# A two-block transformer kernel in split fp32: mask in pieces, opening and second mixer reordered, odd chunks in 512 columns

### What does this kernel compute?

```python
# feed-forward, also with a factor 0.5 in the first block
h = rms_norm(x, g); x = x + (silu(h @ w_gate) * (h @ w_up)) @ w_down      # 1024 -> 2816 -> 1024
# odd mixer: 16 heads of 64 with a 2-d relative bias within a window of the grid
q, k, v = split(rms_norm(x, g) @ odd_w_qkv)
x = x + softmax(q @ k.T * 64**-0.5 + c_rel_bias[...] + mask) @ v @ odd_w_out
# second mixer: latent, differential and sliding-window attention side by side, 16 meta tokens in front
x = x + concat(mla_mixer(...), diff_mixer(...), swa_mixer(...)) @ w_out_2
...
return rms_norm(x, final_norm_2)
```

### What was edited?

In the opening, the first norm's squares are summed by ScalarE along the rows of `x` as loaded, and GpSimd takes the root from that; the split of one block moves behind the first hidden tile. The bias table is built after the second norm, and its mask is added in 56 pieces instead of two. In the odd mixer a chunk is two products per step, and VectorE scales and adds two halves. In the second mixer, splits, copies and small products change places. The last quarter of the output is stored from ScalarE's queue.

```diff
 # GpSimd
+                if j == 0:
+                    pool.wait_ge(row_squares, TT)
+                    chain(nc.gpsimd.tensor_scalar(mean_sq[:, c:c + TT], sq_sum[:, c:c + TT], 1.0 / D, EPS, ALU.mult, ALU.add))
+                    power(rstd[:, c:c + TT], mean_sq[:, c:c + TT]).then_inc(rstd_ready, 1)
+                    return
...
-                pool.wait_ge(x_turned, 4)
-                pool.wait_ge(consts_loaded, 16 * N_CONSTS)
+                pool.wait_ge(x_updated, 4 * INDEX[2] + 4)
...
-                    mask = const_of("near")[:, None, :].broadcast_to([P, 4 * n_rows, GRID_W])
-                    nc.gpsimd.tensor_tensor(rows, rows, mask, ALU.add).then_inc(near_masked, 1)
-                    pool.wait_ge(near_masked, g + 1)
+                    mask = const_of("near")[:, None, :].broadcast_to([P, 2, GRID_W])
+                    for r in range(0, 4 * n_rows, 2):
+                        nc.gpsimd.tensor_tensor(rows[:, r:r + 2], rows[:, r:r + 2], mask, ALU.add).then_inc(near_masked, 1)
+                    pool.wait_ge(near_masked, 2 * n_rows * (g + 1))
...
                 if step == ("norm", 0):
                     load_constants()
                     axial_tables()
+                    query_tables()
+                    rows_rstd(meta_squares, 1, META, RSTD_COL[META_NORM], meta_rstd)
+                if step == ("norm", 2):
                     near_table()
-                    rows_rstd(meta_squares, 1, META, RSTD_COL[META_NORM], meta_rstd)
 # ScalarE
                 if j == 0:
+                    c = RSTD_COL[0]
+                    for t in range(TT):
+                        act.wait_ge(x_loaded, 16 * TT)
+                        nc.scalar.activation(xn[:, t, :], x_rows[:, t, :], ACT.Square, accum_out=sq_sum[:, c + t:c + t + 1]).then_inc(row_squares, 1)
                     act.wait_ge(gain_ready, 1)
...
-                if j == 0:
-                    split_any(2)
-                    for b in range(4):
-                        nc.scalar.activation(x_sq[:, b, :], x_bank(b), ACT.Square).then_inc(squares, 1)
...
+                act.wait_ge(low_ready, 1)
+                act.dma_start(out[0, P:2 * P, 0:512], xn[:, 1, 0:512]).then_inc(low_stored, 16)
...
-                split_any(n0 + 5)
+                if n0:
+                    split_any(n0 + 5)
...
                 tanh(tile0, 0)
+                if not n0:
+                    split_any(n0 + 5)
...
+                    if j == 4:
+                        split(15)
                     if pair[0].diff:
                         copy_probs(pair[1])
                     else:
                         copy_probs(pair[0])
+                    if j == 6:
+                        for i in range(2):
+                            act.wait_ge(diff_turned, i + 1)
+                            nc.scalar.activation(out_pair("second", 3 + i)[:, 0:SEQ], y[:, diff_bank(i), 0:SEQ], ACT.Copy).then_inc(diff_hi, 1)
...
-                    if j < 4:
+                    if j < 3:
                         split(9 + 2 * j)
 # VectorE (second mixer: as ScalarE, and one copy of probabilities goes between two score units)
                 hidden_to_lo(tile0, 0)
+                if not n0:
+                    split_lo(n0 + 5, (n0 + 5) % RING)
...
                     if j + 1 < len(SECOND_PAIRS):
-                        for un in SECOND_PAIRS[j + 1]:
-                            scores(un)
-                    copy_second_probs(j)
+                        scores(SECOND_PAIRS[j + 1][0])
+                        if j in COPY_BETWEEN:
+                            copy_second_probs(j)
+                        scores(SECOND_PAIRS[j + 1][1])
+                    if j not in COPY_BETWEEN:
+                        copy_second_probs(j)
...
-                nc.vector.scalar_tensor_tensor(out=dst, in0=gu[:, c % 2, 1, 0:SEQ], scalar=HD ** -0.5 if c % 2 == 0 else 1.0,
-                                               in1=row6, op0=ALU.mult, op1=ALU.mult).then_inc(qk_ready, 1)
+                if c:
+                    dve.wait_ge(qk_ready, c)
+                chain(nc.vector.scalar_tensor_tensor(out=head_halves, in0=gu[:, c % 2, 1, :].rearrange("p (a c) -> p a c", a=2),
+                                                     scalar=HD ** -0.5 if c % 2 == 0 else 1.0,
+                                                     in1=row6[:, None, :].broadcast_to([P, 2, SEQ]), op0=ALU.mult, op1=ALU.mult))
+                nc.vector.tensor_tensor(dst, head_halves[:, 0, :], head_halves[:, 1, :], ALU.add).then_inc(qk_ready, 1)
...
-                    add_squares(j)
+                    if j > 0:
+                        add_squares(j)
 # TensorE
-                column_sums(j)
+                if j > 0:
+                    column_sums(j)
...
-                    hi, lo = act_t[:, k, 0:SEQ], act_t[:, k, SEQ:]
-                    for i, (part, rhs) in enumerate(((w_hi, hi), (w_hi, lo), (w_lo, hi))):
-                        ins = nc.tensor.matmul(gu[:, c % 2, 1, 0:SEQ], part[:, s, cols], rhs,
-                                               start=(k == 0 and i == 0), stop=(k == KT - 1 and i == 2))
+                    for i, (part, width) in enumerate(((w_lo, SEQ), (w_hi, 2 * SEQ)) if k == KT - 1 else ((w_hi, 2 * SEQ), (w_lo, SEQ))):
+                        ins = nc.tensor.matmul(gu[:, c % 2, 1, 0:width], part[:, s, cols], act_t[:, k, 0:width],
+                                               start=(k == 0 and i == 0), stop=(k == KT - 1 and i == 1))
...
-                    for step in {4: (0, 1, 2), 5: (6, 7, 8), 6: (10, 11, 12)}.get(j, ()):
+                    for step in {4: (0, 1, 2), 5: (6, 7), 6: (10, 11)}.get(j, ()):
                         latent(step)
...
                         second_scores(j + 1)
+                    for step in {5: (8,), 6: (12,)}.get(j, ()):
+                        latent(step)
                     second_turn(j)
```

More of the change, by code:

```diff
@@ L383, in raw_q @@
             return work[:, 0, E_RAW + SEQ * (c % 2):E_RAW + SEQ * (c % 2) + SEQ]
+        head_halves = work[:, 0, 1408:1920].rearrange("p (a c) -> p a c", a=2)
         def query_scale(un):
@@ L426, in build @@
         inner_squares, inner_added = sem("inner_squares"), sem("inner_added")
+        row_squares = sem("row_squares")
         sums_added, sums_made, mean_ready = sem("sums_added"), sem("sums_made"), sem("mean_ready")
-        last_squares, last_gained, low_ready, high_ready = sem("last_squares"), sem("last_gained"), sem("low_ready"), sem("high_ready")
+        last_squares, last_gained, low_ready, high_ready, low_stored = (
+            sem("last_squares"), sem("last_gained"), sem("low_ready"), sem("high_ready"), sem("low_stored"))
         rows_made, rows_copied, x_scaled = sem("rows_made"), sem("rows_copied"), sem("x_scaled")
@@ L484, in build @@
         BIASES = {"odd": (0, 16), "second": (16, N_BIAS)}
+        COPY_BETWEEN = (5, 8)
         META_PROB = {un.u: j % 2 for j, units in enumerate(SECOND_PAIRS) for un in units if not un.diff}
@@ L611, in _ @@
             sp.dma_start(out[0, P:2 * P, 512:1024], xn[:, 1, 512:1024]).then_inc(stored, 16)
-            sp.wait_ge(low_ready, 1)
-            sp.dma_start(out[0, P:2 * P, 0:512], xn[:, 1, 0:512]).then_inc(stored, 16)
-            sp.wait_ge(stored, 16 * 3)
+            sp.wait_ge(stored, 16 * 2)
+            sp.wait_ge(low_stored, 16)
         @block.gpsimd
@@ L644, in norm_rstd @@
                 i, c = INDEX[j], RSTD_COL[j]
+                if j == 0:
[3 more added lines that the diff above has]
+                    return
                 if j == 7:
                     sum_inner_squares()
-                pool.wait_ge(mean_ready, i + 1)
+                pool.wait_ge(mean_ready, i)
                 if j == 7:
@@ L783, in near_table, with query_tables @@
                     rows = near_rows.rearrange("p h r c -> p (h r) c")
-                    mask = const_of("near")[:, None, :].broadcast_to([P, 4 * n_rows, GRID_W])
-                    nc.gpsimd.tensor_tensor(rows, rows, mask, ALU.add).then_inc(near_masked, 1)
-                    pool.wait_ge(near_masked, g + 1)
+                    mask = const_of("near")[:, None, :].broadcast_to([P, 2, GRID_W])
+                    for r in range(0, 4 * n_rows, 2):
+                        nc.gpsimd.tensor_tensor(rows[:, r:r + 2], rows[:, r:r + 2], mask, ALU.add).then_inc(near_masked, 1)
+                    pool.wait_ge(near_masked, 2 * n_rows * (g + 1))
                     for i in range(2):
                         pool.dma_start(heads[i], halves_of[i]).then_inc(near_stored, 16)
-                pool.wait_ge(near_stored, 64)
+            def query_tables():
+                pool.wait_ge(x_turned, 4)
+                pool.wait_ge(row_squares, TT)
                 pool.dma_start(q_turned, a["const"][:, N_CONST:N_CONST + N_TURNED]).then_inc(q_table_loaded, 16)
@@ L1194, in second_mix @@
                         latent_copy(step)
[L1195 to L1198, removed]
                 for un in SECOND_PAIRS[-1]:
```

(30 more changed lines are left out.)

### Where does the old version spend its time?

One profiled execution on the slowest core, in us unless ns is written; L12 is line 12 of the kernel. 1 busy time (PEld: TensorE's weight loads), 2 busy tenths in 40 slices (PEclk: granted clock), 3 DMA queues, 4 the chain that ended last, 5 costly groups with the idle time before them and its releaser, 6 DMA issues.

```text
span 1302.6 us, 24400 instructions
## 1 busy us (share of the span) xinstructions
PE 1276.8 (98%) x8491; PEld 1139.2 (87%) x8491; DVE 996.7 (77%) x1864; ACT 733.9 (56%) x1327; POOL 128.8 (10%) x202
## 2 busy tenths in 40 slices
PE   7999999999999999999999999999999999999997
PEld 6989999789999998999989889999998968888886
DVE  6878778968877779777786769877776676877775
ACT  5545555766555556555565556555556554655553
POOL 3321002310000000000003202000005410000000
PEclk9999999999999999999999999999999999999999
DMA  9998655726766656666649537766657412666650
GB/s 262 267 248 267 188 186 149 174 78 197 211 185 186 192 162 197 191 192 187 185 144 260 178 102 233 214 186 192 190 156 175 141 46 81 198 191 189 183 175 33
DMA packets 295612, 233.57 MB, mean 179 GB/s; under 512 B 13180, under 2 KB 270532, under 8 KB 295552
## 3 DMA queue, kind: packets, MB, share of 16 engines
q1 hardware_dynamic: 288576, 214.07, 56.1%
q0 software_dynamic: 6688, 18.60, 5.8%
q10 hardware_dynamic: 288, 0.10, 0.0%
HBM read 229.79 MB, written 7.55 MB: 182 GB/s over the span
## 4 chain that ended last, share of the span: by engine, by line
PE 90%; DVE 4%; DMA 2%; ACT 2%; issue 1%; POOL 0%; POOLq 0%; ACTq 0%; DVEq 0%; SPq 0%
PE gu L2004 43%; PE y L2016 16%; PE y L2096 4%; PE gu L2385 4%; PE y L2058 3%; PE gu L2212 2%; PE y L2039 2%; PE gu L2181 2%; PE gu L2039 2%; DMA sb_w_raw<-in_ffn_w_gate 2%; PE gu L1971 1%; PE y L2423 1%; DVE sb_w_lo L1344 1%; PE gu L2400 1%; PE y L2412 1%
## 5 line engine op out<-in xcount | busy, mean ns | idle before, releaser
L2004 PE MATMUL gu<-sb_act_t,sb_w_hi 128*128 128x512 f32 x1680 | 589.2, 395 | 0.5 <-DVE sb_w_lo L1344 0.5
L1344 DVE TENSOR_TENSOR sb_w_lo<-sb_w_raw,sb_w_hi 128x1024 fp32r<-128x1024 f32 (+1 forms) x405 | 498.0, 1234 | 95.3 <-ACT sb_w_hi L900 89.3
L900 ACT ACTIVATE sb_w_hi<-sb_w_raw 128x1024 fp32r<-128x1024 f32 (+1 forms) x405 | 423.8, 1052 | 69.7 <-PE y L2016 30.9
L2004 PE MATMUL gu<-sb_act_t,sb_w_lo 128*128 128x256 f32 x1680 | 435.4, 280 | 0.0
L2004 PEld LDWEIGHTS gu<-sb_act_t,sb_w_hi 128*128 128x128 f32 x1680 | 308.1, 188 | 56.1 <-DVE sb_w_lo L1344 0.6
L2004 PEld LDWEIGHTS gu<-sb_act_t,sb_w_lo 128*128 128x128 f32 x1680 | 316.8, 189 | 14.9
L2016 PE MATMUL y<-sb_hid_t,sb_w_hi 128*128 128x256 f32 x1216 | 220.0, 281 | 3.1 <-DVE sb_hid_t L1498 3.1
L964 ACT ACTIVATE sb_work<-gu 128x256 f32<-128x256 f32 x220 | 83.7, 382 | 233.3 <-PE gu L2004 228.8
L2016 PEld LDWEIGHTS y<-sb_hid_t,sb_w_hi 128*128 128x128 f32 x1216 | 191.9, 189 | 6.8 <-DVE sb_w_lo L1344 3.4
L2016 PE MATMUL y<-sb_hid_t,sb_w_lo 128*128 128x256 f32 x608 | 170.9, 281 | 0.0
L1477 DVE TENSOR_TENSOR sb_work<-gu,sb_work 128x256 f32<-128x256 f32 x220 | 92.6, 423 | 95.9 <-ACT sb_work L964 95.8
(11 more groups left out here) (353 smaller groups left out, 1645.2 us busy)
## 6 DMA issues: line engine op xcount, KB each, us to landing
sb_w_raw<-in_ffn_w_gate SPq DMA_DIRECT2D x88, 512.0 KB, 3.9
sb_w_raw<-in_ffn_w_up SPq DMA_DIRECT2D x88, 512.0 KB, 3.9
sb_w_raw<-in_ffn_w_down SPq DMA_DIRECT2D x88, 512.0 KB, 3.8
sb_w_raw<-in_odd_w_qkv SPq DMA_DIRECT2D x24, 512.0 KB, 6.0
sb_w_raw<-in_w_gate SPq DMA_DIRECT2D x22, 512.0 KB, 3.9
sb_w_raw<-in_w_up SPq DMA_DIRECT2D x22, 512.0 KB, 3.9
sb_w_raw<-in_w_down SPq DMA_DIRECT2D x22, 512.0 KB, 3.6
sb_w_raw<-in_even_w_in SPq DMA_DIRECT2D x12, 512.0 KB, 3.8
```

What stands on the lines that cost most here:

```text
L900: nc.scalar.activation(w_hi[:, slot, 0:w], w_raw[:, slot, 0:w], ACT.Copy).then_inc(hi_done, 1)
L1344: nc.vector.tensor_tensor(w_lo[:, slot, 0:w], w_raw[:, slot, 0:w], w_hi[:, slot, 0:w].bitcast(F32), ALU.subtract).then_inc(lo_done, 1)
L2004: ins = nc.tensor.matmul(gu[:, b, w, 0:width], part[:, s, cols], act_t[:, k, 0:width], start=(k == 0 and i == 0), stop=(k == KT - 1 and i ...
```

### How fast was the old version?

| | |
|---|---|
| time, median of 3 runs | 1301.82 us (1301.63 to 1303.07) |
| profiled execution: time, span | 1304.67 us, 1302.6 us |
| granted TensorE clock, mean | 0.995 |
| busy share: PE, PEld, DVE, ACT, POOL | 98%, 87%, 77%, 56%, 10% |
| chain that ended last, by engine | PE 90%, DVE 4%, DMA 2%, ACT 2%, issue 1% |
| PE's longest waits, whole span | 6.2 us for the gain rows at the start, 3.1 for the hidden tile (L1498), 1.6 for turned probabilities (L1671) |

### What was expected?

TensorE, 98% busy, was taken to bound the kernel, so only its stalls and low-clock stretches could be won. Opening 3.8, odd mixer 0.6 and second mixer with store 2.2 sum to 6.6 us: 1295.2 us, likely between 1291 and 1299.

### Faster or slower?

The kernel needs nearly the same time, 0.25% less.

The changed kernel took 1298.50 us (median of 19 runs, 1296.16 to 1301.32); the kernel before took 1301.82 beside it (median of 19, 1297.98 to 1304.43). The ratio is 0.9975, with a 95% interval of 0.9965 to 0.9984: 3.3 us faster. The profiled execution took 1298.04 us with a span of 1296.1, against 1304.67 and 1302.6 before. So the traces differ by 6.5 us, twice as much as the medians: the execution before that was profiled is 2.9 us above its median.

The account below looks back on a forecast made before the run.

Parts of the forecast that it names:

- the opening: First norm: ScalarE's square sums let the second tile's split go 2.6 us earlier, 1.8 us of low clock returns; 3.8 us won.
- the odd mixer: 512+256 column products save 0.8 us over 128 steps; VectorE's added 13 us just fits its idle 13.0; 0.6 us won.
- the second mixer: Reordered split removes a 0.9 us wait before the copies; half of 2.3 us at the lower clock returns; 2.0 us.
- the last store: End of the kernel: the store issued by ScalarE wins 0.2 us, counted within the second mixer's 2.2.
- The strongest way to slower: Odd mixer: full VectorE falls 0.8 us behind TensorE in each of 14 chunks, 11 us, giving 1306; slower 0.04.

### Why was the prediction half right?

The forecast was 6.6 us faster, 1295.2 us, the sum of three gains: 3.8 in the opening, 0.6 in the odd mixer, 2.2 in the second mixer and the last store. Measured were 3.3 us, 1298.5. The direction was right and so were two of the three places; the odd mixer lost time, and the size was half. **The main cause is the bias table for the odd mixer, whose new place the sum put at nothing without a reason.** The change moves its building from the first feed-forward into the second, and there its transfers share the DMA engines with the weights: weight blocks landed after 11 us instead of 4.6, one after 17.24, and TensorE waited 2.7 us. With the building of the table left out, the changed kernel took 1295.09 us, 3.4 less than its median (2.6 by the ratios to the kernel before), that feed-forward fell from 188.9 to 185.7 us and the wait was gone. With only the additions of its mask left out and the transfers kept, that feed-forward still took 187.3 us and the wait was 1.0. The Trainium skill says in "DMA: Bandwidth & Descriptors", section "Issuing engines are not separate DMA queues", that transfers interleave on the same 16 DMA engines whichever engine started them. The trace agrees: GpSimd's transfers delayed those that SyncE had issued.

One thing stays open. The kernel before pays for the table too, in its first feed-forward, and no run measured it without the table. So what the table costs the changed kernel is measured; how much of the missing 3.3 us its move accounts for is not. The other two pieces that fell short are the opening, which kept 2.5 to 3.0 of its 3.8 us, and the odd mixer, which lost 1.0 where 0.6 was to be won; the second mixer won 1.1 more than forecast.

Step by step:

- *The opening, 3.8 us from VectorE's adds of squares and a low clock.* The mechanism held, but it was sized too large. The second tile's first product started at 17.29 us instead of 20.06 (2.8 us), the products after it ran at the full granted clock instead of 0.60 to 0.55 between 20 and 24 us, and the first down product came at 23.54 instead of 27.95, 4.4 us earlier. The next down products came only 3.0 earlier, at 33.30 instead of 36.34: TensorE had to wait for a weight block that took 10.27 us to land. The table has no part in this: they came at 33.66, behind a block of 10.48 us, with the table left out, and at 35.89, behind one of 12.14, with its mask left out. Against the kernel with only the table moved, the first feed-forward ended 2.5 us earlier (190.1 against 192.6). With the opening changed and the table left in the first feed-forward, all was lost: the kernel took 1304.5 us and was slower than before (ratio 1.0022), as TensorE ran ahead, met a weight block that took 17.14 us, and waited 6.5 us. Opening and table had to move together; the table moved alone gave nothing either (1303.0 us, ratio 1.0018).
- *The odd mixer, 0.6 us: VectorE's added work just fits its idle time.* This step failed, by sign. The products gained about what was forecast: the stage got 1.0 us longer with 1.9 us of new waits, so 0.9 was won on them (0.8 in the sum). VectorE's work per chunk grew from 0.42 to 1.11 us, about the 0.8 that was expected. But the sum of its idle time was the wrong measure. A wait arises at one place, where nothing covers it: the last key chunk has no query chunk behind it, so TensorE stands until VectorE has scaled (0.61) and added (0.43) its halves, 1.4 us, and once more for 0.5 near the start. With the odd mixer's part alone the stage took 118.6 us instead of 117.7 and the waits were the same 1.9.
- *The second mixer, 2.0 us: 0.9 from a wait and half of 2.3 for 20 products at the lower clock.* The size was too small, and the reason for its larger half was wrong, so that its right sign is in part luck. Those 20 products took 4.73 us before and 4.47 after, at a granted clock of 1.00 between 1040 and 1060 us. Only their first 0.5 us were at the lower clock before (0.50 from 1050 to 1051 us, 0.89 in the next, 1.00 from 1052 to 1055): both operands are plain float32, not the fp32r halves whose 0.120 us were laid beside them. The stage still got 3.3 us shorter (131.3 to 128.0, the same with the second mixer's order alone). TensorE's waits in it fell from 3.7 us (1.6, 0.9, 0.6 and 0.6) to 1.4 (0.6, 0.5 and 0.3), which is 2.3, though the 0.9 that was to go away only fell to 0.5; and the scores and turns just ahead of those products, where the clock really was low, went from 1.24 and 1.47 us to 0.90 and 0.81, which is 1.0. With 0.3 of the 20 products that makes 3.6, near the 3.3.
- *The last store, 0.2 us.* Nothing: from the last matmul's start to the end of the span it is 7.8 us before (1294.8 to 1302.6) and 7.9 after (1288.2 to 1296.1).
- *The strongest way to slower, VectorE falling behind by 0.8 us in each of 14 chunks.* It did not: two waits, not fourteen.

By stages the two traces give 7.7 us won in the first feed-forward, 3.1 lost in the second, 1.0 lost in the odd mixer and 3.3 won in the second mixer, 6.9 in all, near the 6.5 between the spans. The medians differ by 3.3. The first number is the loose one: three traces of kernels with the old opening and the old place of the table ended that stage at 197.8, 197.5 and 194.5 us, depending on whether TensorE waited (3.1, 2.6 or 0 us) for the weight block beside the table. Against the one without a wait the sum is 4.4 - 3.1 - 1.0 + 3.3 = 3.6 us; that this comes so near is in part luck, as the first down products of that execution came 1.6 us later than in the execution before (29.59 against 27.95). So the execution that the forecast was read from was one of the longer ones, and rows of a single execution can't tell that: its mean granted clock was 0.995, and of 35 more runs of that kernel the nine at 0.995 took 1304.23 to 1305.23 us, the thirteen at 0.998 or 0.999 1298.27 to 1300.78. How often the wait occurs, and what the slowest runs lose, was not traced.

### What carries over to other kernels?

When a change moves a piece of work, price it at its new place as well as at its old one: 5376 KB of transfers (7 of 256 KB and 8 of 448 KB), of which the forecast had no term, made the second feed-forward 2.1 and 3.1 us longer in two traces, and in the first one TensorE waited 0, 2.6 or 3.1 us beside them, 6.5 where it ran ahead. And a lead in the opening is worth only what the weight stream behind it allows. Idle time summed over a stage does not say that added work fits; look for the place where the next engine stands directly behind it, here the last turn of the loop. And before a slow stretch is put down to the clock, compare it with a row of the same operand type and read the granted clock of that stretch.

### What did the runs show of the hardware?

A GpSimd addition of 128 x 1792 elements (73.00 to 77.08 us, kernel before) held up a VectorE subtraction with two operands in SBUF that began at 74.00: it took 4.17 us instead of 1.22. In the kernel with the opening alone it was 3.83. In pieces of 128 x 128, as in the changed kernel, the same subtraction took 1.48. The Trainium skill says in "SBUF — State Buffer", section "Who interferes with whom", that a VectorE instruction with two SBUF inputs contends with a GpSimd instruction that reads SBUF, and that the port pair the two share is an exclusive lock. The trace agrees for the long addition: 77.08 plus about 1.1 us is the end at 78.17. With pieces the cost was 0.26 us for one subtraction.

With 128 x 128 weights, products of 256 columns took 0.120 us on fp32r halves (8.63 / 72, kernel before) and 0.224 (4.47 / 20, changed kernel) on plain float32 operands, both at a granted clock of 1.00.
